# Matmuls of ones by ones in front of TensorE's waits in the norms of a fused transformer kernel

## The edit

`stay_warm(n)` puts n matmuls of 512 columns, ones by a broadcast of one column of ones, into TensorE's queue. They write bank 7 of the accumulation memory, which nothing reads there. They stand in front of the waits of both kinds of norm, behind the last spread of each norm, and (3 or 4 of them) in front of each wait of `project_first` but the first.

```diff
+        def stay_warm(n):
+            for _ in range(n):
+                pe.matmul(psum[:, 7, :], onesr[:], onesr[:, 0:1].broadcast_to([P, 512]), start=True, stop=True)
+
-        def project_first(ws, segs):
+        def project_first(ws, segs, beside=0):
             banks = [[tiles.take(pe) for _ in segs] for _ in ws]
             for k in range(KT):
+                if k:
+                    stay_warm(beside)
                 wait_ready()
...
         def layer_stats():
             b = tiles.take(pe)
+            stay_warm(11)
             wait_ready()
             column_sums(b, 0, S0)
+            stay_warm(5)
             wait_ready()
             column_sums(b, 4, S1).then_inc(v["tile_done"], 1)
             _, (_, shift, _, root), _ = layer_norm_scratch(v)
+            stay_warm(1)
             spread(6, shift)
+            stay_warm(3)
             spread(4, root)
+            stay_warm(16)
 
         def rms_stats(segs, at=1024):
+            wide = len(segs) > 1
+            stay_warm(18 if wide else 11)
             wait_ready()
             b = tiles.take(pe)
...
             mm.then_inc(v["tile_done"], 1)
+            stay_warm(2)
             wait_ready()
             for lo, hi, c in SPANS[2 - len(segs):]:
                 spread_tokens(5 - c, v["sc"][:, 40 + lo // P:40 + hi // P])
+            stay_warm(16 if wide else 11)
...
         def mlp(segs, beside=None):
-            project_first([weights()], segs)
+            project_first([weights()], segs, 4)
...
         rms_stats(ALL_SEGS, 0)
-        project_first([weights()], ALL_SEGS)
+        project_first([weights()], ALL_SEGS, 4)
...
         with loop(2, SECOND_TILES, 162, SECOND_READY, 0, diff_counts.per_layer("pe")):
-            project_first([weights()], X_SEGS)
+            project_first([weights()], X_SEGS, 3)
...
 def attention_pe(...):
-    project_first([weights()], ALL_SEGS)
+    project_first([weights()], ALL_SEGS, 4)
```

## The computation

```python
def rms_norm(x, g):                       # first block, 2 layers, 2 norms each
    xf = x.astype(jnp.float32)
    y = xf * lax.rsqrt(jnp.mean(xf * xf, axis=-1, keepdims=True) + EPS)
    return (y * g.astype(jnp.float32)).astype(x.dtype)

def sqrelu_mlp(h, w1, w2):
    return jnp.square(jax.nn.relu(h @ w1)) @ w2

def _layernorm(x, g, b):                  # second block, 2 layers, 2 norms each
    xf = x.astype(jnp.float32)
    mu = jnp.mean(xf, axis=-1, keepdims=True)
    var = jnp.mean(jnp.square(xf - mu), axis=-1, keepdims=True)
    y = (xf - mu) * lax.rsqrt(var + LN_EPS) * g.astype(jnp.float32) + b.astype(jnp.float32)
    return y.astype(x.dtype)
...
        merged = (g[:, :, 0] * (o_mla @ wb[:MLA_OUT])
                  + g[:, :, 1] * (o_diff @ wb[MLA_OUT:MLA_OUT + DIFF_OUT])
                  + g[:, :, 2] * (o_mem @ wb[MLA_OUT + DIFF_OUT:]))
        x = _layernorm(DEEPNORM_ALPHA * x + merged @ w_out[l], ln1_g[l], ln1_b[l])
        f = jnp.square(jax.nn.relu(x @ mlp_w1[l])) @ mlp_w2[l]
        x = _layernorm(DEEPNORM_ALPHA * x + f, ln2_g[l], ln2_b[l])
```

## Where the time went without the edit

| what | before |
|---|---|
| median of 3 runs | 4305.46 us |
| span of the profiled execution | 4300.8 us |
| TensorE busy (PE) | 3983.3 us, 93% |
| VectorE busy (DVE) | 2080.8 us, 48% |
| GpSimd busy (POOL) | 1648.3 us, 38% |
| ScalarE busy (ACT) | 1500.1 us, 35% |

### One profiled run, no edit

One profiled execution on the slowest core, in us unless ns is written; L12 is line 12 of the kernel. 1 busy time (PEld: TensorE's weight loads), 2 busy tenths in 40 slices (PEclk: granted clock), 3 DMA queues, 4 the chain that ended last, 5 costly groups with the idle time before them and its releaser, 6 DMA issues.

```text
span 4300.8 us, 62447 instructions
## 1 busy us (share of the span) xinstructions
PE 3983.3 (93%) x20764; PEld 3344.5 (78%) x20764; DVE 2080.8 (48%) x3374; ACT 1500.1 (35%) x2430; POOL 1648.3 (38%) x2044
## 2 busy tenths in 40 slices
PE   7899889999979889999899999899989999998997
PEld 6788779999967767887676778688866767887886
DVE  5655654322347764235737622532356475225225
ACT  2221221111235543222645633322245455333223
POOL 1111123333321115566243345465632433554655
PEclk7899989999989999999999999899989999999998
DMA  5333211111110002322121122233211211322222
GB/s 182 130 130 123 78 50 53 61 63 59 64 40 20 25 18 93 98 93 94 45 74 54 54 83 94 65 98 98 93 60 40 79 49 55 98 89 71 96 96 89
DMA packets 92774, 328.55 MB, mean 76 GB/s; under 512 B 10240, under 2 KB 12544, under 8 KB 92544
## 3 DMA queue, kind: packets, MB, share of 16 engines
q1 hardware_dynamic: 90928, 323.61, 22.8%
q10 hardware_dynamic: 1616, 1.90, 0.1%
HBM read 323.38 MB, written 2.10 MB: 76 GB/s over the span
## 4 chain that ended last, share of the span: by engine, by line
issue 65%; POOL 34%; POOLq 1%
POOL Wl L267 34%; POOLq L262 0%; POOLq L264 0%; POOLq L267 0%; POOLq L148 0%; POOLq L261 0%; POOLq L3371 0%
## 5 line engine op out<-in xcount | busy, mean ns | idle before, releaser
L267 POOL TENSOR_TENSOR Wl<-raw,Wh 128x256 fp32r<-128x256 f32 x2040 | 1648.1, 838 | 2651.9 <-ACT Wh L379 2651.7
L379 ACT ACTIVATE Wh<-raw 128x1024 fp32r<-128x1024 f32 x510 | 540.1, 1059 | 1748.8 <-PE psum L1113 1743.3
L1111 PE MATMUL psum<-Hh,Wh 128*128 128x512 f32 (+1 forms) x2704 | 1041.0, 385 | 72.6 <-DVEq L1972 24.7
L1112 PE MATMUL psum<-Hl,Wh 128*128 128x512 f32 (+1 forms) x2704 | 1015.9, 376 | 0.0
L1113 PE MATMUL psum<-Hh,Wl 128*128 128x512 f32 (+1 forms) x2704 | 1015.2, 375 | 0.0
L1111 PE MATMUL psum<-Gh,Wh 128*128 128x512 f32 (+3 forms) x2032 | 753.1, 371 | 27.3 <-DVEq L1972 16.3
L1113 PE MATMUL psum<-Gh,Wl 128*128 128x512 f32 (+3 forms) x2032 | 746.1, 367 | 0.0
L1112 PE MATMUL psum<-Gl,Wh 128*128 128x512 f32 (+3 forms) x2032 | 746.0, 367 | 0.0
L1111 PEld LDWEIGHTS psum<-Hh,Wh 128*128 128x128 f32 x2704 | 517.5, 191 | 198.8 <-issue 56.6
L1113 PEld LDWEIGHTS psum<-Hh,Wl 128*128 128x128 f32 x2704 | 517.3, 191 | 72.5
L1112 PEld LDWEIGHTS psum<-Hl,Wh 128*128 128x128 f32 x2704 | 518.6, 192 | 65.8 <-issue 1.9
(11 more groups left out here) (339 smaller groups left out, 4733.2 us busy)
## 6 DMA issues: line engine op xcount, KB each, us to landing
raw<-in_wstream SPq DMA_DIRECT2D x510, 512.0 KB, 3.4
stage<-in_ada SPq DMA_DIRECT2D x80, 512.0 KB, 4.2
M<-in_ada SPq DMA_DIRECT2D x16, 512.0 KB, 5.4
X<-in_xT SPq DMA_DIRECT2D x1, 2048.0 KB, 14.8
out<-X SPq DMA_DIRECT2D x8, 256.0 KB, 2.0
X<-in_ctxT SPq DMA_DIRECT2D x1, 1024.0 KB, 9.9
M<-in_memT ACTq DMA_DIRECT2D x1, 1024.0 KB, 5.3
M<-in_axial ACTq DMA_DIRECT2D x1, 512.0 KB, 3.6
```

Source lines behind the costliest of these rows:

```text
L267: last = pool.tensor_tensor(Wl[:, s, c], raw[:, s, c], Wh[:, s, c].bitcast(F32), ALU.subtract)
L379: act.activation(Wh[:, s], raw[:, s], ACT.Copy).then_inc(v["w_high"], 1)
L1111: pe.matmul(dst, a[0], b[0], start=first, stop=False)
L1112: pe.matmul(dst, a[0], b[1], start=False, stop=False)
```

## Timing with the edit

Run time stayed within half a per cent, up by 0.18%.

| what | before | after |
|---|---|---|
| median of 18 runs each | 4305.36 us | 4313.62 us |
| ratio, 95% interval | | 1.0018 [1.0012, 1.0024] |
| span of the profiled execution | 4300.8 us | 4309.0 us |
| TensorE busy | 3983.3 us | 4063.3 us |
| matmuls of TensorE | 20764 | 21250 |

A forecast was written before the change was run, and what follows sets the result against it. TensorE was taken to set the pace nearly everywhere, waiting in the norms for VectorE and ScalarE, where its clock falls to 0.50. Terms -6 - 2.6 + 4.7 + 4.7 came close to zero: 4304 us predicted, 4289 to 4316.

The forecast's parts named there:

- the layer norms: Four layer norms: sums and roots' spread 1.9 us less each, last waves giving back about 0.5; together about -6 us.
- the first norm has no wait: First norm: TensorE comes straight to the sums; 18 rows delay them by about 6 us, 4.7 net.
- the head of the loop has no wait: First pass of the loop, first projection: TensorE busy throughout, so 7 times 3 matmuls are 4.7 us of pure delay.
- the last waves of a wide norm: Two later wide norms: save about 2.8 us each, last two waves give back 1.5; together -2.6.
- The narrow norm: Norm over the 512 latent tokens: the change was to leave it about level.
- At 1.00 both halve: 1.9 us less: Layer norm: last column sums (1.87 us) and roots' spread (2.07 us) both halve at full clock.
- The faster end: Late last-wave releases hide rows, first sums not urgent, full clock speeds projections: about 4290 us; chance of faster 0.32.

## Review

### Why the prediction was wrong

The forecast was 4304 us, no change to speak of; measured were 4313.62 against 4305.36 us, ratio 1.0018 [1.0012, 1.0024]. The time lies within the range given; the sign of the small difference was missed, because one term, the layer norms, was off by 9 us. The forecast's own terms add up to +0.8 us, and 4304 is 1.5 us less than before. A row is one added matmul of ones, a wave is a first projection's work on one tile of features behind its wait, and the distance is how much later the same matmul starts after the change.

**The main cause.** Matmuls of ones stand in TensorE's queue in front of projections whose operands are already there, where there is no wait to fill. With the 3 or 4 rows in front of each wave of the first projections left out, and nothing else, the kernel took 4298.27 us, ratio 0.9982 [0.9972, 0.9991]: those rows alone cost 0.36%, more than the whole loss. With the rows in front of the waves alone added to the kernel before it took 4318.1 us, ratio 1.0023 [1.0013, 1.0032]. With the 18 rows of the first norm left out alone it was 1.0006 [0.9997, 1.0016]; with both left out 4298.33 us, 0.9974 [0.9965, 0.9984], no lower a median than with only the rows of the waves left out. What is then left of the change, rows in the other norms, most of them in real waits, makes the kernel faster.

**Right: the first norm has no wait.** The prediction had 18 rows delaying its sums by about 6 us, 4.7 net. The sums started 6.47 us later, the last wave 5.1 us later. With these rows left out the stretch took 4 us less; how much of that stays in the whole time is not shown, since in two of the four traces without them the first mixer got about 3 us longer.

**Right: the head of the loop has no wait.** It had 21 rows at 4.7 us. The distance between the traces grows there from 4.56 to 9.28 us, 4.7. The mixer behind takes 1.5 of it back.

**Right in kind: the last waves of a wide norm.** The two later norms over all 768 tokens were to save 2.8 us each and give 1.5 back (two waves that stand 1.9 instead of 1.30 us apart give 1.2, so the sum was 0.3 too high). The second norm saved 2.6 on the way to its first wave and gave 1.3 back, net 1.3 as forecast. The third saved only 1.6, since the clock fell to 0.50 in its spreads (2.55 us for twelve, where the second norm's took 1.60), and came to net 0.3. The narrow norm, over 512 tokens, was to be level and lost 0.6: it saved 0.9 on the way to its first wave, and its waves gave 1.5 back.

**The step that failed: "At 1.00 both halve: 1.9 us less" for a layer norm's sums and roots' spread, and "about -6" for four.** The price was right: where the clock is at 1.00, each of the two groups takes 1.05 us. But the rows were taken to hold the clock, because TensorE would no longer be idle, and in all four layer norms it fell all the same, during the second sums, with TensorE idle for no more than 0.68 us at a time. The roots' spread took 1.99 us in the first of them, 2.07 before. All four norms were also priced by the first one, where TensorE waited 1.16 us between the spread of the shift and that of the roots. In the second and the fourth it had no wait there, and three rows at the low clock delayed the roots' spread by 1.1 us (the distance goes from 7.52 to 8.61) and by 0.8 us (8.11 to 8.88). The way to the first wave got shorter by 0.4 us in the first and third and longer by 0.6 in the second. The waves behind then cost 0.6, 1.3 and 1.8 us instead of 0.5 each: in the kernel before, the last waves behind the first norm stood 1.45 and 1.23 us apart at the low clock, those behind the third 0.79 and 0.69 at the full one, and with rows both stand 1.6 to 1.7 apart. So the four brought +3.1 us (+0.2, +1.9, +1.4, -0.4) instead of -6.

The Trainium skill, page "TensorE: Matmul & The Clock Gate", section "Part 1: The HAM clock gate", says that the chip judges the activity in a window that runs freely and does not start with the kernel, so that the place where the clock changes differs from run to run. No run shows the window itself, but the traces agree on the place: the same rows held the clock at 1.00 through the spreads of the second norm (1.60 us) and not through those of the third (2.55), in the kernel without the first norm's 18 rows it was the other way round (2.65 and 1.60), and with rows also between the short matmuls it fell in two of four equal layer norms. The same section gives idleness as what lowers the clock; here it fell with TensorE idle for no more than 0.68 us at a time, and the measurement decides.

**The sum.** Each norm with its waves, and the head of the loop, from the distances of the two traces: 5.1 - 1.3 - 0.3 + 0.6 + 4.7 + 3.1 = 11.9 us. The stages between gave 3.6 back, mostly behind the second layer norm, where TensorE had waited 3.01 us for GpSimd's part of the weights and now waits 1.22, and where the clock is then 1.00 instead of 0.50 for 3.4 us. That leaves the 8.2 us between the two spans. Against the forecast's terms the layer norms are 9.1 us worse, the two later wide norms 1.0, the narrow norm 0.6 and the first 0.4, and the stages between, which the forecast put at nothing, are 3.6 better.

**The faster end** that the prediction named needed late releases of the last waves and first sums that are not urgent. The releases were not late: in both traces the last two waves behind every norm that has waves follow without a wait. And the first sums were on the chain: the first wave behind them came 3.8 us later.

**Left open.** How the 0.9974 of the kernel without both kinds of loss divides: by its trace the norms account for some 2.4 us of it, the measured gain is 7 to 15 us, and the traced execution, 5 us over its kernel's median, shows no gain as a whole (span 4301.2 against 4300.8 us). And why the clock falls with TensorE nearly always busy: that short matmuls of 1 or 128 columns are too little work is only argued. With rows also between them the clock held in two layer norms and had fallen before they could act in the other two, and no run took away the 0.68 and 0.19 us of idle time that were left in front of the sums.

### What to carry to other kernels

Put filler work (here the matmuls of ones) in an in-order queue only where the trace shows idle time just ahead of the wait, at each place and in each wave of a loop, and not at one norm for all (two of the four layer norms lacked the wait that the first one has): in a shared helper it also stands where operands are ready, and there every filler is pure delay (21 of them cost 4.7 us in one place). Count what the clock can give back before adding them: matmuls on the chain at 0.50, and no more; waves that another engine paces gain nothing. Where the clock is already low at the start of the wait, fillers run at half speed and can outlast it (18 took 6.56 us).

### What the runs showed of the hardware

- The clock can fall with TensorE almost never idle: in a layer norm with 11 rows of 512 columns, sums of one column, 5 rows, and sums again, it went from 1.00 to 0.50 at about 2755.5 us, after gaps of 0.68 and 0.19 us.
- A clock that stays up can fall at a worse place. Waves of three matmuls at 0.50 keep TensorE busy for 3.2 us of 4 and the clock had risen at 3144 us, before the dense projection; at 1.00 the same waves keep it busy for 1.9 us of 4, the clock fell just after 3140 us, and the last five waves and the start of the dense stretch ran at 0.50, for 2.2 us of loss.
- Matmuls of ones by ones count as work: with them in the waits of the narrow norm the clock stays at 1.00 and its eight spreads take 1.16 us, where without them it falls to 0.50 and they take 2.08. In the first norm the clock rose from 0.50 to 1.00 within the 6.56 us of 18 such matmuls, at 45.3 us; in the kernel before it rose at 55.0.
